# A fused decoder layer on one core: q and k stored on SyncE's queue, lambda multiplied in on GpSimd

## The chip, the cores and the metric

The kernel runs on one core of a Trainium2 chip. The metric is the device time in microseconds (us) of one execution, lower is better. The engines of the core run side by side and wait for each other by semaphores: TensorE (PE), VectorE (DVE), ScalarE (ACT), GpSimd (POOL), and SyncE (SP), which here only issues transfers. Each engine works through its own instructions in the order in which they stand. Transfers run on 16 DMA engines; GpSimd and SyncE issue them, each on a queue of its own.

## The reference, cut to what matters

A layer of a decoder over 2048 tokens of width 1024. One projection `z = rms_norm(x) @ w_in` gives the inputs of two kinds of heads: four of a gated recurrence (HGRN2), and four of differential attention. Attention is what the change touches:

```python
q = rms_norm(zq.reshape(shp), q_gain) * (DIFF_HEAD_DIM ** -0.5)
k = rms_norm(zk.reshape(shp), k_gain)
lam = exp(sum(lam_q1 * lam_k1)) - exp(sum(lam_q2 * lam_k2)) + lam_init
...
scores = jnp.einsum("bqhcd,bkhcd->bhcqk", qb, k)
probs = jax.nn.softmax(jnp.where(mask, scores, MASK_VALUE), axis=-1)
weights = probs[:, :, 0] - lam * probs[:, :, 1]
o = jnp.einsum("bhqk,bkhv->bqhv", weights, v)
```

Behind it come the output projection, a mixture of 16 experts and an embedding gate.

## The kernel before

The program is one list of instructions per engine with semaphores set by hand. Its parts in order are `project_in` (0 to 715 us in the profile), `recurrence` (to 891), `attention` (to 1313), then the output projection, the experts and the embedding.

`project_in` takes the tokens in 4 groups `g` of 512. In a group it forms 28 tiles of 128 x 512, one for each slot number `n`: four each of `zi`, `zq`, `zf` (in two halves), `zg`, `dq`, `dk` and `dv`. Each is 24 products of 128 x 512 on TensorE into one of 4 PSUM banks, and is then evicted into one of 6 tiles `st` by ScalarE or VectorE. All engines loop over `n` up to `final` and look up in tables what belongs to it: weights are split at `split_at`, pieces of work on a recurrence unit `u` (16 in all) stand at `phases`, and the tiles of q and k, called items `v` (32 in all, 8 in a group), have four later stages in `items`: stage 0 at `n + 1` (sums of squares), 1 at `n + 2` (scaling by VectorE, L714), 2 at `n + 4` (TensorE transposes, L814; ScalarE rounds to `in_hi`, L586; VectorE takes the rest as `in_lo`, L720), 3 at `n + 5` (`store_item`: both go to `qkT` in HBM).

`hi` and `lo` have two buffers each. ScalarE's `in_hi` of item `v` waits until both stores of item `v - 2` have landed:

```python
if v >= 2:
    act.wait_ge(qk_out[v % 2], v // 2 * 32)
act.activation(hi[:, v % 2], turned_item(v), ACT.Copy, scale=gcol[:, i:i + 1]).then_inc(c["qhi_ok"], 1)
```

GpSimd issues the stores of the evicted tiles (L460), of items (L465, L467) and of finished units (`decayed`, L495), and does arithmetic for the units between them (L475, L483, L490). SyncE issues the loads: weights (L395), x (L387), the inputs of units (L404, L410, L416), and behind all of these the first loads of the recurrence (`rec_ident`, `rec_qk`, `rec_masks`, `rec_v`). In the last group the units stand closer, so that they overlap the items. The recurrence takes 16 blocks `t` of 128 tokens; `rec_qk` of a block is 1.8 MB, with three buffers.

`attention` takes 64 rows of queries `G` (4 heads, 16 blocks of 128 queries), each against 1 to 4 chunks of 512 keys. For each chunk TensorE forms two sets of scores, VectorE takes the negated maxima (`att_nm`, L1350), ScalarE the exponentials (L1284). `coefficients(G)` on VectorE turns the sums into `coef`: one factor for the first set, one times `-lambda` for the second; `lamvec` holds 1 and `-lambda`. GpSimd multiplies the second set by its factor (L1260), VectorE combines both (L1385). In `coefficients`, `own(...)` gives an instruction a semaphore and waits for it.

## Time and profile before

| | us |
|---|---|
| median of 3 runs | 2711.02 (2710.98 to 2718.75) |
| the profiled execution | 2713.74 |
| its span | 2711.7 |
| busy: PE / DVE / ACT / POOL | 2491.8 / 1928.7 / 1653.3 / 706.9 |

The span goes from the first instruction to the last. Busy time is the time in which an engine's instructions ran; issuing a transfer counts a little on GpSimd's row (0.5 to 0.9 us each) and stands for SyncE under SPq. In the rows below a time in brackets, as `[8.04 <-DVE in_st L714]`, is the idle time of the engine ahead of that instruction and what ended it.

### The profile page before, as it was taken

What the parts mean: (1) busy time and instruction counts of PE and PEld (TensorE: products, weight loads), DVE (VectorE), ACT (ScalarE), POOL (GpSimd) and SP (SyncE); (2) the same over time, 40 slices, a digit from 0 to 9 for tenths busy, and PEclk for the clock granted to TensorE, in tenths of its full rate; (3) what the DMA queues carried; (4) which work ended last, traced back from release to release, by engine and by line L of the source; (5) the groups of instructions that cost most, each with busy time, mean ns of one, the idle gap of its engine ahead of it and who ended that gap; (6) DMA issues with size and microseconds to landing.
All of it is one profiled execution on the core that took longest, in us unless ns stands there. A gap on an engine that the chain in (4) does not pass through costs nothing.

```text
span 2711.7 us, 40182 instructions
## 1 busy us (share of the span) xinstructions
PE 2491.8 (92%) x12868; PEld 2086.1 (77%) x12868; DVE 1928.7 (71%) x2767; ACT 1653.3 (61%) x2798; POOL 706.9 (26%) x690
## 2 busy tenths in 40 slices
PE   6999999997687888888799969999999999998998
PEld 5887887886576677777688858888888888876886
DVE  3475756656566889889424479999999999995452
ACT  4657657465221678778322238888888888884441
POOL 0243343434222556556100021000000000002332
PEclk9999999998899999999899969999999999998999
DMA  5578786866898615600543264446564666114442
GB/s 183 191 201 258 225 243 220 226 217 208 253 303 248 121 25 105 121 13 9 185 148 144 89 233 143 159 147 247 178 225 149 245 240 248 62 39 156 148 137 88
DMA packets 206776, 459.61 MB, mean 169 GB/s; under 512 B 15792, under 2 KB 76336, under 8 KB 202288
## 3 DMA queue, kind: packets, MB, share of 16 engines
q1 hardware_dynamic: 139088, 291.05, 31.7%
q0 software_dynamic: 67552, 166.82, 20.6%
q8 instruction: 77, 1.26, 0.2%
q14 instruction: 59, 0.48, 0.1%
HBM read 328.25 MB, written 129.57 MB: 169 GB/s over the span
## 4 chain that ended last, share of the span: by engine, by line
PE 48%; issue 1%; DVE 1%; DMA 1%; POOL 0%; ACT 0%; SPq 0%; DVEq 0%; POOLq 0%
PE out_psM L1917 7%; PE moe_psG L2303 3%; PE moe_psG L2305 3%; PE moe_psG L2304 3%; PE moe_psU L2305 3%; PE moe_psU L2303 3%; PE moe_psU L2304 3%; PE moe_psY L2305 3%; PE moe_psY L2304 3%; PE moe_psY L2303 3%; PE ple_psG L2656 2%; PE ple_psG L2658 2%; PE ple_psG L2657 2%; PE moe_psT L2297 1%; PE out_psL L1936 1%
## 5 line engine op out<-in xcount | busy, mean ns | idle before, releaser
L2223 DVE TENSOR_TENSOR moe_wl<-moe_w,keep_wh 128x1024 fp32r<-128x1024 f32 x564 | 656.6, 1222 | 46.4 <-ACT keep_wh L2149 46.0
L2149 ACT ACTIVATE keep_wh<-moe_w 128x1024 fp32r (+1 forms) x564 | 565.5, 1053 | 61.5 <-PE moe_psU L2305 34.7
L1260 POOL TENSOR_SCALAR att_pr<-att_pr,att_coef 128x512 f32<-128x512 f32 (+3 forms) x160 | 236.2, 1488 | 156.9 <-DVE att_coef L1373 114.5
L837 PE MATMUL in_psM<-in_whi,in_hhi 128*128 128x512 f32 x640 | 257.6, 402 | 8.1 <-DVE in_wlo L678 6.1
L837 PE MATMUL in_psM<-in_whi,in_hlo 128*128 128x512 f32 x640 | 252.7, 395 | 0.0
L837 PE MATMUL in_psM<-in_wlo,in_hhi 128*128 128x512 f32 x640 | 252.5, 394 | 0.0
L678 DVE TENSOR_TENSOR in_wlo<-in_wraw,in_whi 128x2048 fp32r<-128x2048 f32 (+1 forms) x64 | 146.6, 2291 | 126.9 <-ACT in_whi L544 126.9
L1284 ACT ACTIVATE att_pr<-att_psS,att_nm 128x512 f32<-128x512 f32 (+3 forms) x320 | 196.4, 620 | 47.3 <-DVE att_nm L1350 44.4
L1350 DVE TENSOR_REDUCE att_nm<-att_psS 128x2 f32<-128x1024 f32 (+3 forms) x160 | 169.8, 1062 | 48.3 <-PE att_psS L1451 29.6
L1448 PE MATMUL att_psS<-att_khi,att_qs 128*128 128x512 f32 (+3 forms) x320 | 141.2, 442 | 40.4 <-ACT att_pr L1284 36.8
L2120 POOL DMA_INDIRECT moe_x<-xn_rows,keep_xidx x47 | 49.5, 1054 | 484.1 <-PE moe_psT L2297 473.0
L1474 PE MATMUL att_psO<-att_v,att_wT 128*128 128x128 f32 x1088 | 150.9, 281 | 9.6 <-ACT att_wT L1295 8.1
L2303 PE MATMUL moe_psG<-keep_wh,moe_xh 128*128 128x512 f32 x376 | 152.5, 406 | 3.7 <-DVE moe_xl L2233 3.7
L2303 PE MATMUL moe_psY<-keep_wh,moe_hTh 128*128 128x512 f32 x376 | 151.6, 403 | 3.9 <-DVE moe_wl L2223 3.9
L837 PEld LDWEIGHTS in_psM<-in_whi,in_hhi 128*128 128x128 f32 x640 | 122.7, 192 | 34.1 <-DVE in_wlo L678 7.4
L2305 PE MATMUL moe_psG<-keep_wh,moe_xl 128*128 128x512 f32 x376 | 148.0, 394 | 0.0
L2305 PE MATMUL moe_psY<-keep_wh,moe_hTl 128*128 128x512 f32 x376 | 148.0, 394 | 0.0
L2304 PE MATMUL moe_psY<-moe_wl,moe_hTh 128*128 128x512 f32 x376 | 147.9, 393 | 0.0
L2304 PE MATMUL moe_psG<-moe_wl,moe_xh 128*128 128x512 f32 x376 | 147.5, 392 | 0.0
L2305 PE MATMUL moe_psU<-keep_wh,moe_xl 128*128 128x512 f32 x376 | 146.4, 389 | 0.0
L2303 PE MATMUL moe_psU<-keep_wh,moe_xh 128*128 128x512 f32 x376 | 146.3, 389 | 0.0
L2304 PE MATMUL moe_psU<-moe_wl,moe_xh 128*128 128x512 f32 x376 | 146.3, 389 | 0.0
(328 smaller groups left out, 6175.6 us busy)
## 6 DMA issues: line engine op xcount, KB each, us to landing
in_wraw<-w_in SPq DMA_DIRECT2D x48, 1024.0 KB, 7.0
moe_w<-w_gate SPq DMA_DIRECT2D x16, 2048.0 KB, 10.5
moe_w<-w_up SPq DMA_DIRECT2D x16, 2048.0 KB, 15.4
moe_w<-w_down SPq DMA_DIRECT2D x16, 2048.0 KB, 21.1
decayed<-in_o POOLq DMA_DIRECT2D x16, 1796.0 KB, 9.0
rec_qk<-decayed SPq DMA_DIRECT2D x16, 1796.0 KB, 10.9
y_rows<-moe_y POOLq DMA_DIRECT2D x47, 512.0 KB, 4.3
tok<-in_st POOLq DMA_DIRECT2D x48, 256.0 KB, 4.5
```

The lines of the kernel that those rows point to most:

```text
L678: dve.tensor_tensor(wlo[:, S1 % 2, k0:k0 + KD // 2, 0:w], wraw[:, m % RAW, :, 0:w], whi[:, S1 % 2, k0:k0 + KD // 2, 0:w].bitcast(F32), ALU ...
L837: last = pe.matmul(out_, l, r, start=(k == 0 and i == 0), stop=(k == KD - 1 and i == 2))
L1260: pool.tensor_scalar(pr1[:, G % 3, cut], pr1[:, G % 3, cut], coef[:, G % 2, 1, j:j + 1], None, ALU.mult).then_inc(scaled, 1)
L1284: act.activation(dst[:, j * CK:j * CK + w], psS[n % 2][:, c, 0:w], ACT.Exp, bias=nm[:, G % 2, c, j:j + 1], accum_out=sums[:, G % 2, c, j:j ...
L1350: dve.tensor_reduce(nm[:, G % 2, :, j:j + 1], psS[n % 2][:, :, 0:w], AX.X, ALU.max, negate=True).then_inc(max_ok, 1)
L1474: last = pe.matmul(psO[G % 2][:, 0:P], wT[:, n % 2, k, :], front.v[h][:, t, :], start=(t == 0), stop=(t == i))
L1917: last = pe.matmul(psM[:, n], l[:, b, k], r[:, k, cut], start=(k == 0 and i == 0), stop=(k == KD - 1 and i == 2))
L2149: act.activation(wh[:, ring(t, n)], raw(n, slot), ACT.Copy).then_inc(wh_ok, 1)
L2223: dve.tensor_tensor(wl[:, ring(t, n)], raw(n, slot), wh[:, ring(t, n)].bitcast(F32), ALU.subtract).then_inc(wl_ok, 1)
L2303: pe.matmul(out, hi[:, b, k], wh[:, r, j], start=start, stop=False)
L2304: pe.matmul(out, hi[:, b, k], wl[:, r, j], start=False, stop=False)
L2305: return pe.matmul(out, lo[:, b, k], wh[:, r, j], start=False, stop=stop)
```

## The change

There are two parts. The stores of items move from GpSimd's list to SyncE's, at the same stage of `n`, ahead of a unit's loads and behind those of weights and x. Since SyncE can't convert types, `qkT` is declared as plain F32 and the tiles are stored as F32 words; the loads of `qkT` into `att_qs`, `att_khi` and `att_klo` stay on GpSimd. And `coef` no longer holds lambda: GpSimd multiplies by `coef` and by `lamvec[:, 1:2]` in one instruction, VectorE loses the product with `lamvec`, and in rows with one chunk the reciprocal writes `coef` itself, behind a wait for the combination of the row two before.

```diff
+            def store_item(v):
+                t, i, b = v // 8 * GT + v % GT, v // GT % 2, v % 2
+                sp.wait_ge(c["qhi_ok"], v + 1)
+                sp.dma_start(qkT[i, 0][:, :, t * P:(t + 1) * P], hi[:, b].bitcast(F32)).then_inc(qk_out[b], 16)
+                sp.wait_ge(c["qlo_ok"], v + 1)
+                sp.dma_start(qkT[i, 1][:, :, t * P:(t + 1) * P], lo[:, b].bitcast(F32)).then_inc(qk_out[b], 16)
...
                     if at_ - 6 == n:
                         load_x(t)
+                for stage, v in items.get(n, []):
+                    if stage == 3:
+                        store_item(v)
                 for u, p in phases.get(n, []):
                     if p == 0:
                         load_unit(u)
...
-            def store_item(v):
-                t, i, b = v // 8 * GT + v % GT, v // GT % 2, v % 2
-                pool.wait_ge(c["qhi_ok"], v + 1)
-                pool.dma_start(qkT[i, 0][:, :, t * P:(t + 1) * P], hi[:, b]).then_inc(qk_out[b], 16)
-                pool.wait_ge(c["qlo_ok"], v + 1)
-                pool.dma_start(qkT[i, 1][:, :, t * P:(t + 1) * P], lo[:, b]).then_inc(qk_out[b], 16)
...
-                for stage, v in items.get(n, []):
-                    if stage == 3:
-                        store_item(v)
                 for u, p in phases.get(n, []):
                     phase(u, p)
...
-                    pool.tensor_scalar(pr1[:, G % 3, cut], pr1[:, G % 3, cut], coef[:, G % 2, 1, j:j + 1], None,
-                                       ALU.mult).then_inc(scaled, 1)
+                    pool.tensor_scalar(pr1[:, G % 3, cut], pr1[:, G % 3, cut], coef[:, G % 2, 1, j:j + 1], lamvec[:, 1:2],
+                                       ALU.mult, ALU.mult).then_inc(scaled, 1)
...
                     own(dve.reciprocal(inv[:], tot[:]))
-                    own(dve.tensor_tensor(invl[:], inv[:], lamvec[:], ALU.mult))
                     dve.tensor_tensor(coef[:, u, :, 0:nj], ex[:, :, 0:nj],
-                                      invl[:].unsqueeze(2).to_broadcast([P, 2, nj]), ALU.mult).then_inc(stat_ok, 1)
+                                      inv[:].unsqueeze(2).to_broadcast([P, 2, nj]), ALU.mult).then_inc(stat_ok, 1)
                 else:
                     dve.wait_ge(exp_ok, upto(G, 4) * 2)
-                    own(dve.reciprocal(inv[:], sums[:, u, :, 0]))
-                    dve.tensor_tensor(coef[:, u, :, 0], inv[:], lamvec[:], ALU.mult).then_inc(stat_ok, 1)
+                    if G >= 2:
+                        dve.wait_ge(comb_ok, upto(G - 2, 4))
+                    dve.reciprocal(coef[:, u, :, 0], sums[:, u, :, 0]).then_inc(stat_ok, 1)
...
-    qkT = scratch("qkT", (2, 2, P, NH, S), F32R)
+    qkT = scratch("qkT", (2, 2, P, NH, S))
```

SyncE's order at the end of the projection, before: the loads of units 14 and 15, the branch into the recurrence, and its first loads.

```order
L404 DMA in_lf<-hgrn_f 128x512
L410 DMA in_km<-hgrn_k 128x512
L416 DMA in_q<-hgrn_q 128x512
L404 DMA in_lf<-hgrn_f 128x512
L410 DMA in_km<-hgrn_k 128x512
L416 DMA in_q<-hgrn_q 128x512
L923 UNCONDITIONAL_BRANCH
L950 DMA rec_ident<-ident 128x128
L935 DMA rec_qk<-decayed 128x4x898
L952 DMA rec_masks<-masks 128x640
L941 DMA rec_v<-tok 128x512
```

SyncE's order now, at the loads of unit 15: the two stores of item 24, the unit, the stores of item 25.

```order
L401 DMA qkT<-in_hi 512x1x128
L403 DMA qkT<-in_lo 512x1x128
L411 DMA in_lf<-hgrn_f 128x512
L417 DMA in_km<-hgrn_k 128x512
L423 DMA in_q<-hgrn_q 128x512
L401 DMA qkT<-in_hi 512x1x128
L403 DMA qkT<-in_lo 512x1x128
```

The stores of items 26 to 31 follow there in the same manner, and this is the end of that list: the stores of items 30 and 31, and the start of the recurrence.

```order
L401 DMA qkT<-in_hi 512x1x128
L403 DMA qkT<-in_lo 512x1x128
L401 DMA qkT<-in_hi 512x1x128
L403 DMA qkT<-in_lo 512x1x128
L923 UNCONDITIONAL_BRANCH
L950 DMA rec_ident<-ident 128x128
L935 DMA rec_qk<-decayed 128x4x898
L952 DMA rec_masks<-masks 128x640
L941 DMA rec_v<-tok 128x512
L954 DMA rec_gain<-hgrn_out_norm 128x128
L935 DMA rec_qk<-decayed 128x4x898 x2
```

So all stores of items but that of 24 stand behind the last unit's loads, and the first loads of the recurrence stand behind the last item's stores.

GpSimd's order in the same place, before: stores of items 25, 26, 27 and 28 among the work of units 14 and 15.

```order
L465 DMA qkT<-in_hi 512x1x128
L467 DMA qkT<-in_lo 512x1x128
L495 DMA decayed<-in_o 128x3592
L475 TENSOR_SCALAR in_km<-in_km,in_lbs 128x512
L465 DMA qkT<-in_hi 512x1x128
L467 DMA qkT<-in_lo 512x1x128
L460 DMA tok<-in_st 128x512
L465 DMA qkT<-in_hi 512x1x128
L467 DMA qkT<-in_lo 512x1x128
L483 TENSOR_TENSOR in_eH<-in_cum 128x512 x3
L460 DMA tok<-in_st 128x512
L465 DMA qkT<-in_hi 512x1x128
```

And now:

```order
L498 DMA decayed<-in_o 128x3592
L478 TENSOR_SCALAR in_km<-in_km,in_lbs 128x512
L470 DMA tok<-in_st 128x512
L486 TENSOR_TENSOR in_eH<-in_cum 128x512 x3
L470 DMA tok<-in_st 128x512
```

The rest of GpSimd's list keeps its order. In the file after the change the lines of the projection lie 3 to 10 further down; those of attention keep their numbers up to L1371.

## Rows read from the trace of the kernel before

**Rows 1.** Stages: start:end, length, busy (x instructions) of PE, PEld, DVE, ACT, POOL, then clock, DMA share, GB/s.
```profile
0.00:600.00 600.00, 572.98 (x2601) 473.72 (x2602) 349.93 (x386) 371.00 (x536) 192.22 (x236) 1.00 0.71 220
600.00:715.10 115.10, 82.43 (x345) 66.50 (x344) 65.06 (x88) 55.91 (x100) 49.79 (x52) 0.85 0.63 202
715.10:891.00 175.90, 132.71 (x1088) 125.52 (x1088) 121.46 (x249) 37.69 (x97) 39.15 (x48) 0.99 0.88 267
891.00:1313.00 422.00, 365.32 (x2400) 303.65 (x2400) 349.14 (x739) 317.07 (x962) 248.23 (x181) 0.96 0.31 64
```

**Rows 2.** Timeline of PE, 690 to 726 us: start, us, engine, line, operation [idle before].
```profile
690.33 1.12 PE L814 MATMUL in_psT<-in_ident,in_st 128*128 128x128 f32 x4 [8.04 <-DVE in_st L714]
699.75 0.66 PE L814 MATMUL in_psT<-in_ident,in_st 128*128 128x128 f32 x4 [1.44 <-DVE in_st L714]
...
715.11 3.46 PE L1131 MATMUL rec_psA<-rec_qk 128*128 128x128 f32 x16 [9.25 <-DVE in_lo L720]
...
725.60 1.11 PE L1149 MATMUL rec_psU<-rec_v,rec_kDT 128*128 128x128 f32 x8
```

**Rows 3.** Timeline of ACT, 667 to 714 us.
```profile
667.87 0.69 ACT L586 ACTIVATE in_hi<-in_psT,in_gcol 128x512 fp32r<-128x512 f32 x1 [3.52 <-DMA qkT<-in_lo]
...
688.21 0.69 ACT L586 ACTIVATE in_hi<-in_psT,in_gcol 128x512 fp32r<-128x512 f32 x1 [16.60 <-DMA qkT<-in_lo]
...
704.20 0.69 ACT L586 ACTIVATE in_hi<-in_psT,in_gcol 128x512 fp32r<-128x512 f32 x1 [4.98 <-DMA qkT<-in_lo]
713.28 0.69 ACT L586 ACTIVATE in_hi<-in_psT,in_gcol 128x512 fp32r<-128x512 f32 x1 [8.39 <-DMA qkT<-in_lo]
```

**Rows 4.** Timeline of POOL, 664 to 673 us.
```profile
664.35 0.78 POOL L467 DMA_DIRECT2D qkT<-in_lo  x1
667.24 0.55 POOL L495 DMA_DIRECT2D decayed<-in_o  x1 [2.10 <-DVE in_o L755]
...
672.71 0.78 POOL L467 DMA_DIRECT2D qkT<-in_lo  x1
```

**Rows 5.** Timeline of SP's queue, 666 to 672 us.
```profile
666.71 0.32 SPq L416 DMA_DIRECT2D in_q<-hgrn_q  x1
...
667.58 0.42 SPq L935 DMA_DIRECT2D rec_qk<-decayed  x1
...
671.67 43.55 SPq L935 DMA_DIRECT2D rec_qk<-decayed  x2
```

**Rows 6.** Transfers issued in 660 to 700 us: count, KB each, median us to landing.
```profile
qkT<-in_lo POOLq DMA_DIRECT2D x3, 256.0 KB, 3.4
...
rec_masks<-masks SPq DMA_DIRECT2D x1, 320.0 KB, 14.4
```

**Rows 7.** The tile `rec_qk`: its 16 loads.
```profile
DMA to landing us min/median/max: 8.5/10.9/17.4
```

**Rows 8.** Waits in 0 to 600 us: sum, times, longest.
```profile
ACT in_hi L586 <- DMA qkT<-in_lo: 55.6, 13, 6.0
```

**Rows 9.** The page's part 6: the weight loads of 1 MB.
```profile
in_wraw<-w_in SPq DMA_DIRECT2D x48, 1024.0 KB, 7.0
```

**Rows 10.** Timeline of DVE: `coef` of two rows of queries that follow each other.
```profile
1066.53 0.17 DVE L1373 TENSOR_TENSOR att_coef<-att_ex,att_invl 128x8 f32<-128x8 f32 x1
...
1075.02 0.17 DVE L1373 TENSOR_TENSOR att_coef<-att_ex,att_invl 128x8 f32<-128x8 f32 x1
```

**Rows 11.** Groups by line and shape: count | busy us, mean ns | idle before.
```profile
L1372 DVE TENSOR_TENSOR att_invl<-att_inv,att_lamvec 128x2 f32<-128x2 f32 x48 | 7.7, 160 | 1.6
...
L1260 POOL TENSOR_SCALAR att_pr<-att_pr,att_coef 128x512 f32<-128x512 f32 x112 | 185.1, 1663 | 119.1 <-DVE att_coef L1373 114.5 <-DVE att_coef L1378 4.7
L483 POOL TENSOR_TENSOR in_eH<-in_cum 128x512 f32<-128x512 f32 x48 | 62.3, 1364 | 29.0 <-DVE in_cum L732 28.9
...
L1260 POOL TENSOR_SCALAR att_pr<-att_pr,att_coef 128x128 f32<-128x128 f32 x16 | 12.6, 789 | 2.2 <-DVE att_coef L1378 2.2
```

**Rows 12.** The tile `att_psS` in 891 to 1313 us: who waited for it (us, times).
```profile
  DVE att_nm L1350: 46.1, 38
```

More of the change, by code:

```diff
@@ L113, in place_attention @@
         front.small = ([at.sb(n, [P, 2, 2, 4]) for n in ("nm", "sums")] + [at.sb("low", [P, 2])] +
-                       [at.sb(n, [P, 2, 4]) for n in ("dlt", "ex", "exs")] + [at.sb(n, [P, 2]) for n in ("tot", "inv", "invl")] +
+                       [at.sb(n, [P, 2, 4]) for n in ("dlt", "ex", "exs")] + [at.sb(n, [P, 2]) for n in ("tot", "inv")] +
                        [at.sb("coef", [P, 2, 2, 4])] + [at.sb(n, [P, 4]) for n in ("oss", "oln", "ors")])
@@ L1185, in attention @@
                                                          front.lamvec, front.eps)
-    nm, sums, low, dlt, ex, exs, tot, inv, invl, coef, oss, oln, ors = front.small
+    nm, sums, low, dlt, ex, exs, tot, inv, coef, oss, oln, ors = front.small
     qs, khi, klo, pr0, pr1, wT, o, osq = front.qs, front.khi, front.klo, front.pr0, front.pr1, front.wT, front.o, front.osq
```

## The prediction, made before the changed kernel ran

> **What bounds the kernel now.** Read first the table of stages, one row for a stretch of the span, with each engine's busy time. TensorE (PE) works nearly without a gap up to 600 us, then is idle for 33 of 115 us, and in attention (891 to 1313 us) it is busy 365 of 422 us beside VectorE (DVE) with 349 [rows 1]. Behind 1313 us no line that is touched runs, and I price that part at nothing.
>
> Next the timeline of 660 to 730 us, engine by engine, since the stores of q and k end there. TensorE stands 8.04 and 1.44 us before the transposes of items 30 and 31, and 9.25 us before the recurrence, so the last product ends at 705.9 [rows 2]. (An item is one 128 x 512 tile of q or k; 32 in all, 8 in a group.) The transposes wait for VectorE's scaling of the item, VectorE stands behind `in_lo`, this behind `in_hi` on ScalarE (ACT), and `in_hi` waits 3.52, 16.60, 4.98 and 8.39 us for a store of q or k to land [rows 3], because `hi` and `lo` have two buffers. The store that ended the longest wait was issued at 672.71 and landed at about 688. GpSimd (POOL) issued it late: its queue stood at the store of `decayed` (667.24, after 2.10 us of waiting) [rows 4]; then it crossed with two loads of `rec_qk`, issued on SyncE (SP) at 667.58 and 671.67 [rows 5]. So the end of the projection hangs on the path that is changed.
>
> Last attention. VectorE is waited for by ScalarE and so by TensorE; on it lie five small coefficient instructions in a row for each of 48 rows of queries with more than one chunk of keys, and two for each of 16 short rows. One row with four chunks takes 1075.02 - 1066.53 = 8.49 us [rows 10]. GpSimd has time to spare: a chunk of 512 takes it 1.66 us, four of them 6.7 of the 8.49 [rows 11].
>
> **The stores, part by part.** 64 issues leave GpSimd's queue and stand on SyncE's. In groups 0 to 2 this is worth nothing: ScalarE waits 55.6 us for these stores before 600 us [rows 8], but TensorE is busy 573 of 600 there [rows 1], since four PSUM banks and the stage numbers cover the delay. Without that cover each late store would cost TensorE its own delay.
>
> In the last group, walking the new order:
> - Store of item 25 now stands behind the three loads of unit 15, whose last was issued at 666.71 [rows 5]. So it goes at about 667.5 instead of about 664, 3.5 us later [rows 4]; `in_hi` of item 27 moves from 667.87 [rows 3] to about 672. TensorE needs what follows only at its transpose of item 29, which at 676 had nothing to wait for; I cost it at 0, with 2 us as the other end.
> - Store of item 26 goes at about 668.5 instead of 672. It no longer meets the two `rec_qk` loads of 1.8 MB, which stand behind all stores in the new order. In the stretch 660 to 700 the median store of these took 3.4 us to land [rows 6]; beside the `decayed` store I give it 7, so it lands at 676 and not 688. Every later item follows 8 to 12 us earlier, and the 8.04 and 1.44 us go: **9.5 us**. The last product ends at 696.4 instead of 705.9.
> - GpSimd's `in_eH` of unit 15 stands behind the store of an eviction that VectorE makes after `in_lo` of item 28; it moves up with it.
>
> **What it takes back.** The recurrence's first loads stand behind the last store on SyncE. Before, `rec_qk` of block 0 was issued at 667.58, some 47 us before its use [rows 2, 5]. Now it can go only when `in_lo` of item 31 is done, at about 691 (its transpose at 699.75 - 9.5, and 1 us), behind two stores and a small load: 693. Landing took 8.5 us at least, 10.9 in the median, 17.4 at most [rows 7]. With little beside it except the last `decayed` store I take 9: the recurrence starts at 702 instead of 715.1, **13 us earlier**, not the 18.7 that both waits would give. Ends: 18.7 (the load hidden after all) and 4 (17.4 us to land).
>
> Then blocks 1 and 2 and `v` of block 1 stand in one queue. Before, the product with that `v` ran at 725.60, 10.5 us after the first product of the recurrence [rows 2]. Now two loads of 1.8 MB and some 1.1 MB of small ones stand between the first block and that `v`. The `masks` load, 320 KB behind one `rec_qk`, took 14.4 us while the median store on GpSimd's queue took 3.4 [rows 6]: on one queue the small load waits for the large ones. At the mean of the recurrence, 267 GB/s [rows 1], the 4.7 MB take 17.6 us and `v` is 7 late. At the shortest landing, 1.8 MB in 8.5 us, of which I put 3.4 (a small store's time) to the start, they take 13 and it is 3 late. Since the last `decayed` store has ended by then, I go by the second: **3 us are given back**; ends 0 and 8. The three-deep ring of `qk` covers the rest. Front part: 13 - 3 = 10 us.
>
> The Trainium skill ("DMA: Bandwidth & Descriptors", section "Queues, rings and completion order") says that each DMA engine takes its rings in turn, packet by packet, and one ring in order. By this rule the stores lose the turn of their own that they had on GpSimd's queue; the row on `masks` agrees, and it is what the second rival below is made of.
>
> **Lambda.** VectorE loses one instruction in each of the 48 long rows (160 ns and 33 ns of gap, so 0.193) and one as small in each of the 16 short ones [rows 11]: 9.3 + 3.1 = 12.4 us. What of it reaches the end? VectorE waited for scores 38 times in the 64 rows of queries, 46.1 us [rows 12]. The 26 rows without such a wait pass their share on whole: 5.0 us. In the other 38 (7.4 us) the wait itself hangs on ScalarE's exponentials, which hang on VectorE; I take 40%, 3 us. **8 us**, ends 4 and 12.4. The new wait on `comb_ok` in a short row is for VectorE's own instruction, done before the maximum ahead of it: 0 to 0.1 us each, 16 times.
>
> GpSimd multiplies twice in one instruction now. No row shows two operations in one instruction there. Lower end: the same 1.66 us. Upper end: the second factor costs as much per column as everything does now, (1663 - 789) / 384 = 2.28 ns [rows 11], so 2.83 us for 512. I take nothing: a product of two whole tensors of 512 columns costs GpSimd 1.36 us, less than this scaling by one factor with its 1.66 [rows 11], so it is not the amount of data that this instruction is slow by; and only a price above (8.49 - 6.65) / 4 = 0.46 us a chunk is felt at all. The Trainium skill ("GPSIMD Engine Reference", "Elementwise — side-by-side cycle accounting") says that a loop with up to two operations per element is bound by its ports, which would make the second factor free. Its own speed for that, about one cycle, is not what this row shows (2.28 ns), so I take from it no number.
>
> **Sum.** The profiled execution took 2713.7 us (span 2711.7 and 2.0 around it). 2713.7 - 10 - 8 = 2695.7. The median of the runs is 2.7 below the profiled execution: **2693**.
>
> **Rivals.**
> 1. GpSimd becomes the bound of attention (the slower side). Place: the rows with four chunks. It decides from 2.12 us a chunk. At 2.4 us the 16 such rows cost 16 x (9.6 - 8.5) = 18 us, which eats both gains: about 2711 with VectorE's 8 gone. At the upper end of 2.83 us they cost 16 x (11.3 - 8.5) = 45 and the rows of three chunks some 10: 2701 + 55 = 2756. For it: the row shows no spare speed. Against: the instruction is already slow for one factor. Chance 10%.
> 2. Stores queue behind weight loads on SyncE in groups 0 to 2. One slot is 24 products and 4 small transposes; 2601 instructions took 573 us [rows 1], 0.22 each, so some 5.8 us, and two slots 11.6. A store, `in_hi` and `in_lo` must fit in them. A 1 MB load takes 7.0 us in the median to land [rows 9]. Were its whole time added to a store's 3.4 and the 1.5 of `in_hi` and `in_lo`, 11.9: just above the limit. Three loads a group stand among the stores; 1 to 3 us lost at each of 9 gives 9 to 27, so 2702 to 2720. Against: most of the 7.0 is start and shared time. Chance 8%.
> 3. The front gain is lost to the late first loads: landing after 17 us and 5 to 8 us behind in blocks 1 and 2. Front -1 to +4, so 2699 to 2704. Chance 16%.
> 4. VectorE's saving meets only waits: attention gives 0 to 2, so about 2700. Chance 10%.
>
> My own forecast, 12 to 26 us faster, has 56%, its own range 2685 to 2699. All told: faster by over 0.3% (below 2702.9; 0.3% is about what a measurement of this kernel can tell from no change) 0.77, made of 56, all of the fourth, 8 of the third and 3 of the others; same 0.13; slower 0.10. For 8 in 10 the range goes from 2680, where both parts give their upper ends, to 2706.
>
> **What would show it.** The waits of ScalarE's `in_hi` for a store behind 660 us fall from 33.5 us to under 10; TensorE's 8.04 us at item 30 is gone; the first product of the recurrence stands at 700 to 704, its wait now one for `rec_qk`; a wait for `rec_v` stands in block 1. GpSimd's scaling of 512 stays at 1.6 to 1.7 us, and attention takes 410 to 418 us, not 422. A scaling above 2.1 us, a recurrence that starts after 708, or gaps of TensorE in 100 to 600 us make me wrong.

## The result, and the profile after

| | us |
|---|---|
| median of the changed kernel, 12 runs | 2710.36 (2706.82 to 2716.17) |
| median of the kernel before on the same chip, 12 runs | 2715.38 (2710.26 to 2721.14) |
| ratio | 0.9983, 95% interval 0.9975 to 0.9991 |
| the profiled execution, and its span | 2716.17, 2714.5 |

The change makes the kernel 4.6 us faster (interval 2.4 to 6.8), where I had forecast 18: 2693 us, and 2680 to 2706 as the range, so the time lies outside it. It is a result within the 0.3% that I had called no change.

The profiled execution is 5.8 us above the median of the twelve. It is behind the profile before already at TensorE's transpose of item 24: 639.62 us here against 637.06. TensorE didn't wait longer up to there (26.8 us in all ahead of 630, 27.0 before), but worked more slowly behind two of its waits. The products from 28.5 us on take 0.63 us each until 34.2, and until 31.9 in the kernel before, and then 0.39; no moved store stands there yet, since the first store of an item goes only at 149 us. And behind a wait of 2.7 us in both, which ends at 263 us (262 before), the granted clock from 260 to 270 us is 0.83 here and 1.00 before. Whether the move has a part in this stays open: of the seven kernels of this text with the stores on SyncE, five profiles have this transpose at 639.6 to 640.6 and two at 636.8 and 637.1; of the seven with the stores on GpSimd, five have it at 636.7 to 637.1, the others at 638.4 and 641.7. So I read distances from that transpose (the reference point), and give both numbers where it matters. The stages, with the same edges as [rows 1]:

```profile
0.00:600.00 600.00, 573.25 (x2589) 473.67 (x2590) 343.94 (x386) 371.73 (x536) 164.51 (x188) 0.99 0.66 218
600.00:715.10 115.10, 84.67 (x363) 68.74 (x362) 69.20 (x93) 57.15 (x102) 40.53 (x40) 0.86 0.60 206
715.10:891.00 175.90, 129.99 (x1046) 122.90 (x1046) 111.51 (x232) 34.21 (x88) 35.41 (x42) 0.97 0.89 269
891.00:1313.00 422.00, 365.21 (x2440) 305.15 (x2438) 348.40 (x686) 314.72 (x967) 149.90 (x180) 0.97 0.32 65
```

TensorE is busy 2.2 us longer ahead of 715.1 and 2.7 us less behind it. The rows that follow show what that comes from: what the projection gains, the recurrence loses. In the last row GpSimd is busy 149.9 us where it was 248.2, which I had not forecast.

**The projection's end.** TensorE before the last transpose and into the recurrence, to be held against [rows 2]:

```profile
693.80 0.66 PE L814 MATMUL in_psT<-in_ident,in_st 128*128 128x128 f32 x4 [0.75 <-DVE in_st L714]
...
713.58 3.76 PE L1131 MATMUL rec_psA<-rec_qk 128*128 128x128 f32 x16 [13.66 <-DMA rec_qk<-decayed]
...
728.51 2.04 PE L1149 MATMUL rec_psU<-rec_v,rec_kDT 128*128 128x128 f32 x8 [3.92 <-DMA rec_v<-tok]
```

The last product ends at 713.58 - 13.66 = 699.9, 60.3 us behind the transpose of item 24; before it was 705.9, 68.8 behind. That is the gain of 8.5 us. But the recurrence doesn't start with it: it starts 13.66 us later, when `rec_qk` has landed. Its start is 74.0 behind the reference point where it was 78.1. ScalarE's `in_hi` behind 660 us, for [rows 3]:

```profile
678.90 0.69 ACT L586 ACTIVATE in_hi<-in_psT,in_gcol 128x512 fp32r<-128x512 f32 x1 [11.99 <-DMA qkT<-in_lo]
...
696.55 0.69 ACT L586 ACTIVATE in_hi<-in_psT,in_gcol 128x512 fp32r<-128x512 f32 x1 [3.07 <-DMA qkT<-in_lo]
```

Two waits for a store are left, 15.1 us in all, of 33.5. And SyncE's own list, for [rows 5]:

```profile
669.27 0.32 SPq L423 DMA_DIRECT2D in_q<-hgrn_q  x1
...
672.64 3.00 SPq L403 DMA_DIRECT2D qkT<-in_lo  x1
...
698.80 1.41 SPq L403 DMA_DIRECT2D qkT<-in_lo  x1
700.38 1.36 SPq L950 DMA_DIRECT2D rec_ident<-ident  x1
701.78 1.67 SPq L935 DMA_DIRECT2D rec_qk<-decayed  x1
703.49 2.06 SPq L952 DMA_DIRECT2D rec_masks<-masks  x1
705.59 1.26 SPq L941 DMA_DIRECT2D rec_v<-tok  x1
...
707.49 1.58 SPq L935 DMA_DIRECT2D rec_qk<-decayed  x2
709.12 2.67 SPq L947 DMA_DIRECT2D rec_g<-tok  x1
711.84 0.44 SPq L941 DMA_DIRECT2D rec_v<-tok  x1
```

`rec_qk` of block 0 goes at 701.8, behind the last store; it went at 667.58. The `rec_v` of the last row is that of block 1, behind 5.4 MB of `rec_qk`: it is issued at 711.84 and TensorE has it at 728.5.

**The recurrence's second block.** TensorE waits 3.92 us for this `rec_v` (row above). Its granted clock then is lower for a while. The windows of 10 us, with the columns of [rows 1], first before and then after:

```profile
720.00:730.00 10.00, 10.00 (x91) 10.00 (x90) 5.50 (x13) 2.06 (x5) 1.27 (x1) 1.00 1.27 370
730.00:740.00 10.00, 6.88 (x58) 6.43 (x57) 8.08 (x15) 1.18 (x4) 1.62 (x2) 1.00 0.83 325
```

```profile
720.00:730.00 10.00, 6.08 (x48) 5.92 (x48) 4.58 (x11) 1.32 (x3) 1.26 (x1) 0.88 1.03 404
730.00:740.00 10.00, 8.19 (x53) 7.84 (x52) 4.60 (x8) 1.71 (x5) 1.27 (x1) 0.78 0.49 160
```

The clock is 1.00 (2.4 GHz) throughout before, and 0.88 and 0.78 after, a mixture with the 1.2 GHz level. The eight products with `rec_v` take 2.04 us and took 1.11 [rows 2]. Once block 1's work is done SyncE can issue `rec_qk` of block 4. It did so 93.3 us behind the reference point (730.35) before, and 96.5 (736.07) after. The recurrence has started 4.1 us earlier and is 3.2 us behind at this load, so 7.3 us are given back: 3.9 are the wait, 2.8 the work from the eight products to this load (7.6 us, where it took 4.8), and 0.5 stand ahead of the wait.

**Attention.** The stores of its output, 16 of them from the first to the last, give its length without the pace of what stood ahead; before and after:

```profile
L1238 SPq DMA_DIRECT2D mix<-att_o x16: 359/360/371, 931.4 to 1307.3; - x16
```

```profile
L1238 SPq DMA_DIRECT2D mix<-att_o x16: 359/360/371, 941.4 to 1310.8; - x16
```

375.9 us before, 369.4 after: 6.5 us of gain. It starts 10.0 us later (7.4 from the reference point) and ends 3.5 later in this profile. Of these 7.4 us, 3.2 were there at `rec_qk` of block 4; the other 4.2 come in the blocks behind, where the next kernel, with the same code in the recurrence, doesn't lose them. The groups by shape, for [rows 11], and the waits for scores, for [rows 12]:

```profile
L1260 POOL TENSOR_SCALAR att_pr<-att_pr,att_coef,att_lamvec 128x512 f32<-128x512 f32 x112 | 99.6, 898 | 203.1 <-DVE att_coef L1372 196.7 <-DVE att_coef L1378 6.4
L1385 DVE SCALAR_TENSOR_TENSOR att_pr<-att_pr,att_coef 128x512 f32<-128x512 f32 x112 | 96.6, 876 | 0.6 <-POOL att_pr L1260 0.6
L1260 POOL TENSOR_SCALAR att_pr<-att_pr,att_coef,att_lamvec 128x128 f32<-128x128 f32 x16 | 13.3, 833 | 2.4 <-DVE att_coef L1378 2.0
```

```profile
  DVE att_nm L1350: 50.2, 39
```

GpSimd's scaling of 512 columns by two factors takes 898 ns; by one it took 1663. VectorE's combination (L1385) is slower for 512 columns, 876 ns where it was 797.

### The profile page after: what moved, and what is told of

Same layout as the page of the kernel before. It is cut to its first block, busy times and chain, and to the rows that moved or that the text cites. A ratio compares the mean times of both kernels' runs of the same rounds, so it can differ in the third digit from the quotient of the medians.

```text
span 2714.5 us, 40118 instructions
## 1 busy us (share of the span) xinstructions
PE 2491.4 (92%) x12868; PEld 2087.2 (77%) x12868; DVE 1916.1 (71%) x2703; ACT 1650.4 (61%) x2798; POOL 569.0 (21%) x626
## 4 chain that ended last, share of the span: by engine, by line
PE 47%; DVE 1%; issue 1%; ACT 1%; DMA 0%; SPq 0%; POOL 0%; ACTq 0%; DVEq 0%; POOLq 0%
PE out_psM L1917 6%; PE moe_psG L2303 3%; PE moe_psG L2305 3%; PE moe_psG L2304 3%; PE moe_psU L2305 3%; PE moe_psU L2304 3%; PE moe_psU L2303 3%; PE moe_psY L2305 3%; PE moe_psY L2304 3%; PE moe_psY L2303 3%; PE ple_psG L2656 2%; PE ple_psG L2658 2%; PE ple_psG L2657 2%; PE moe_psT L2297 1%; PE out_psL L1936 1%
## 5 line engine op out<-in xcount | busy, mean ns | idle before, releaser
L678 DVE TENSOR_TENSOR in_wlo<-in_wraw,in_whi 128x2048 fp32r<-128x2048 f32 (+1 forms) x64 | 136.0, 2125 | 124.5 <-ACT in_whi L544 124.4
L1260 POOL TENSOR_SCALAR att_pr<-att_pr,att_coef,att_lamvec 128x512 f32<-128x512 f32 (+3 forms) x160 | 138.5, 875 | 247.2 <-DVE att_coef L1372 196.7
## 6 DMA issues: line engine op xcount, KB each, us to landing
moe_w<-w_gate SPq DMA_DIRECT2D x16, 2048.0 KB, 10.6
```

The costliest lines, as they stand in the source:

```text
L1260: pool.tensor_scalar(pr1[:, G % 3, cut], pr1[:, G % 3, cut], coef[:, G % 2, 1, j:j + 1], lamvec[:, 1:2], ALU.mult, ALU.mult).then_inc(scal ...
```

## The experiments

Each kernel was timed against the kernel before, 11 or 12 times; the changed kernel with `rec_v` early, with the split order, with both orders together and with the interleaved order only 5 or 6 times. "Gain" is (1 - ratio) x 2715.5, with its 95% interval; a gain is positive when the kernel is faster than before.

### One part at a time

The changed kernel with lambda's code as before:

```diff
-                    pool.tensor_scalar(pr1[...], pr1[...], coef[:, G % 2, 1, j:j + 1], lamvec[:, 1:2],
-                                       ALU.mult, ALU.mult).then_inc(scaled, 1)
+                    pool.tensor_scalar(pr1[...], pr1[...], coef[:, G % 2, 1, j:j + 1], None,
+                                       ALU.mult).then_inc(scaled, 1)
...
+                    own(dve.tensor_tensor(invl[:], inv[:], lamvec[:], ALU.mult))
```

> The stores of q and k on SyncE's queue as plain words; lambda's code as before. Theory 1 (the projection gains, and the recurrence pays it back because its first loads of some 3.6 MB are issued behind the last stores, at 700 to 708 us instead of 667 to 672 us, into a stage that the transfers pace): last product of the projection ends about 8 us earlier than before, the recurrence starts 0 to 4 us earlier, its loads of rec_qk are issued 6 to 9 us later than before by block 13, and the whole is 2 to 5 us slower than before. Theory 2 (the stores' move is worth what I forecast for it, and it is attention that gains less): 5 to 10 us faster than before. Theory 3 (nothing of either reaches the end): within 1 us.

Measured: 2715.39 us, ratio 1.0001 (0.9990 to 1.0012), gain -0.3 (-3.3 to 2.7). The last transpose is at 693.80, the recurrence starts at 713.61, `rec_qk` of block 4 goes at 736.02: to a tenth the places of the changed kernel. The stores' move alone is worth nothing that these runs can tell. Theories 1 (2 to 5 us slower) and 3 (within 1) both reach into the interval; theory 2 doesn't. `rec_qk` of block 13 goes 6.2 us later than before (832.65 against 826.45), or 3.3 from the reference point. Attention's stores begin at 937.1, that is 2.8 us later than before from the reference point and not 7.4.

The kernel before with lambda's part alone (the same lines the other way round):

> Lambda as GpSimd's second factor and VectorE's product gone; the stores on GpSimd's queue as before. Theory 1 (attention's gain is whole and apart from the stores): 6 to 9 us faster than before, of it about 2 us in each head's stretch of 100 us; GpSimd's op of 512 columns near 0.9 us instead of 1.66 us. Theory 2 (the stores' move gives the 4.6 us that both together gained): within 2 us of before. If theory 1 holds, this kernel is also 2 to 5 us faster than the changed one.

Measured: 2709.27 us, ratio 0.9977 (0.9968 to 0.9986), gain 6.2 (3.8 to 8.7). Attention's stores:

```profile
L1238 SPq DMA_DIRECT2D mix<-att_o x16: 359/359/371, 931.3 to 1300.5; - x16
```

It begins where it began and takes 369.2 us instead of 375.9. So attention's gain is whole, and the 4.6 us of the two parts together are this one and about nothing from the other. That this kernel would be 2 to 5 us faster than the changed one isn't shown: 6.2 against 4.6 lies inside both intervals.

### Which half of lambda's part

Before, with a second factor of 1.0 on GpSimd and the product still on VectorE:

```diff
-                    pool.tensor_scalar(pr1[...], pr1[...], coef[:, G % 2, 1, j:j + 1], None,
-                                       ALU.mult).then_inc(scaled, 1)
+                    pool.tensor_scalar(pr1[...], pr1[...], coef[:, G % 2, 1, j:j + 1], lamvec[:, 0:1],
+                                       ALU.mult, ALU.mult).then_inc(scaled, 1)
```

> The kernel before, with a second factor of 1.0 (the first column of lamvec) on GpSimd's scaling; VectorE's product with lambda stays. GpSimd's op of 512 columns goes from 1.66 us to about 0.9 us, as in the changed kernel. Theory A (attention's gain is that of VectorE's missing operation and its wait in each row of queries, as I forecast): within 1.5 us of before. Theory B (attention's gain comes from the shorter scaling): 4 to 7 us faster than before.

Measured: 2714.97 us, ratio 0.9994 (0.9986 to 1.0003), gain 1.6 (-0.8 to 3.8). The scaling takes 898 ns, and the length of attention is 1316.5 - 940.5 = 376.0 us, that of before:

```profile
L1260 POOL TENSOR_SCALAR att_pr<-att_pr,att_coef,att_lamvec 128x512 f32<-128x512 f32 x112 | 99.6, 898 | 209.5 <-DVE att_coef L1373 202.5 <-DVE att_coef L1378 7.0
```

The other half, VectorE's product gone, in the long rows and in the short ones, and one factor on GpSimd. This kernel leaves minus lambda out of its result.

```diff
-                    own(dve.tensor_tensor(invl[:], inv[:], lamvec[:], ALU.mult))
...
-                    own(dve.reciprocal(inv[:], sums[:, u, :, 0]))
-                    dve.tensor_tensor(coef[:, u, :, 0], inv[:], lamvec[:], ALU.mult).then_inc(stat_ok, 1)
+                    if G >= 2:
+                        dve.wait_ge(comb_ok, upto(G - 2, 4))
+                    dve.reciprocal(coef[:, u, :, 0], sums[:, u, :, 0]).then_inc(stat_ok, 1)
```

> The kernel before, with VectorE's product with lambda taken out and GpSimd's scaling left at one factor; minus lambda is thereby left out of the result. GpSimd's op of 512 columns stays at 1.66 us. Theory A: 5 to 8 us faster than before. Theory B: 0 to 2 us faster than before. If both kernels gain about half, the two are terms of one sum.

Measured: 2711.26 us, ratio 0.9985 (0.9976 to 0.9993), gain 4.1 (1.9 to 6.5). The scaling stays near its old price, and the stores of attention go from 933.4 to 1303.2, 369.8 us:

```profile
L1260 POOL TENSOR_SCALAR att_pr<-att_pr,att_coef 128x512 f32<-128x512 f32 x112 | 178.4, 1604 | 123.1 <-DVE att_coef L1372 119.0 <-DVE att_coef L1378 4.1
```

By the length of attention, six of the 6.7 us come with VectorE's product and none of them with the faster scaling. The times agree less sharply: 4.1 us is under the 5 to 8 of theory A, and its interval just touches the 0 to 2 of theory B. Theory A holds by the length of the stage, which is 376.0 us with the faster scaling alone and 369.8 with the product alone gone. The 86 us that GpSimd is freed of at 512 columns (185.1 [rows 11] against 99.6) only lengthen its own waits.

### The first loads of the recurrence

The kernel before, its stores on GpSimd, with the first loads of the recurrence held back by a wait for `in_lo` of item 30 (`last_but_one`):

```diff
             front.x_done(sp)
+            front.last_but_one(sp)
             sp.dma_start(ident[:], ident_in).then_inc(ident_in_, 16)
             load_qk(0)
```

> The kernel before, with one wait more: SyncE issues the recurrence's first loads (identity, rec_qk of block 0, masks, v, gain, rec_qk of block 1) only once in_lo of the last item but one is written, at about 705 us instead of 667 to 672 us. Nothing else moves. Theory 1: the recurrence starts 2 to 6 us later than before (its first product some 13 us behind the issue of rec_qk), rec_qk of block 13 is issued 10 to 16 us later, and the whole is 8 to 15 us slower than before, since these 3.6 MB at 270 GB/s are 13 us of a stage that the transfers fill. Rival (the first loads' time is only their landing, and the recurrence catches up): 0 to 4 us slower.

(These loads are 4.3 MB by the profile's sizes, 2 x 1796 KB and 704 KB of small ones. The 3.6 MB of the expectations are the two `rec_qk` alone.)

Measured: 2715.97 us, ratio 0.9999 (0.9990 to 1.0008), gain 0.3 (-2.2 to 2.7). The rival is right on the time and theory 1 is wrong: 27 us later, these loads cost nothing. The reason isn't that the recurrence catches up; it is in the timelines of ScalarE and TensorE:

```profile
676.98 0.69 ACT L587 ACTIVATE in_hi<-in_psT,in_gcol 128x512 fp32r<-128x512 f32 x1 [5.79 <-DMA qkT<-in_lo]
...
692.99 0.69 ACT L587 ACTIVATE in_hi<-in_psT,in_gcol 128x512 fp32r<-128x512 f32 x1 [4.97 <-DMA qkT<-in_lo]
712.51 0.69 ACT L587 ACTIVATE in_hi<-in_psT,in_gcol 128x512 fp32r<-128x512 f32 x1 [18.83 <-DMA qkT<-in_lo]
```

```profile
688.54 0.66 PE L815 MATMUL in_psT<-in_ident,in_st 128*128 128x128 f32 x4 [0.77 <-DVE in_st L715]
...
714.34 3.63 PE L1133 MATMUL rec_psA<-rec_qk 128*128 128x128 f32 x16 [19.66 <-DVE in_lo L721]
```

The wait of 16.60 us of [rows 3] is 5.79 here, and the last transpose stands at 688.5 instead of 699.75. So some 11 of those 16.6 us came from the loads that crossed the store of item 26. But then the loads, issued from 695, cross the store of item 29: `in_hi` of item 31 waits 18.83 us, and the recurrence starts at 714.3, as before. The collision has moved, not gone.

The changed kernel, all first loads ahead of the last six items' stores on SyncE (`FIRST_LATE` is 26, and `late_stores` calls `store_item` for items 26 to 31):

```diff
                 for stage, v in items.get(n, []):
-                    if stage == 3:
+                    if stage == 3 and v < FIRST_LATE:
                         store_item(v)
...
             load_qk(1)
+            front.late_stores()
             for t in range(NT):
```

> The changed kernel, with the recurrence's first loads (identity to rec_qk of block 1) issued on SyncE's queue ahead of the stores of the last six items (26 to 31), which follow behind them. Theory 1 (the loads' lateness is what gave the gain back): the loads are issued at about 670 us again, the recurrence starts at about 702 to 708 us and its blocks are 8 to 12 us ahead of the changed kernel's; the whole is 6 to 10 us faster than the changed kernel, 11 to 15 us faster than before. Rival (stores behind 3.6 MB of loads in one queue): item 26's stores land 10 us or more after their issue, ScalarE waits that long at in_hi of item 28, the projection ends where the kernel before ended it or later, and the whole is within 3 us of the changed kernel.

Measured: 2709.40 us, ratio 0.9979 (0.9970 to 0.9987), gain 5.7 (3.5 to 8.1), so 1 us better than the changed kernel, inside the noise. The rival is right on the time and on the waits: `in_hi` waits 12.12 and 11.79 us, as the stores of item 26 stand behind 4.3 MB in one queue. The recurrence still starts at 712.05, ahead of the changed kernel, and then loses it:

```profile
712.05 2.02 PE L1135 MATMUL rec_psA<-rec_qk 128*128 128x128 f32 x16 [0.94 <-PE in_psM L840]
...
727.42 2.05 PE L1153 MATMUL rec_psU<-rec_v,rec_kDT 128*128 128x128 f32 x8 [5.68 <-DMA rec_v<-tok]
```

`rec_v` of block 1 stands behind `rec_qk` of block 2, which waits in the program until the projection's products are done (it goes at 711.96, and this `rec_v` at 715.72). Nothing in the program holds back the `rec_v` itself at that point. This gave the next theory: the early start is lost to the order of the loads around it.

### The order of rec_v and rec_qk

The changed kernel, `rec_v` of block 1 behind that of block 0:

```diff
             load_v(0)
+            load_v(1)
             sp.dma_start(gain[:], out_norm.broadcast_to([P, P])).then_inc(gain_in, 16)
             load_qk(1)
...
-                if has(t + 1):
+                if t and has(t + 1):
                     load_v(t + 1)
```

> The changed kernel, with rec_v of block 1 loaded right behind rec_v of block 0, ahead of rec_qk of blocks 1 and 2 and of rec_g, instead of behind them. Theory 1 (the recurrence's second block waits for rec_v, 4 us, and TensorE then works some 4 us at the lower clock, 3 us more; this is where the projection's gain went): no wait for rec_v at block 1, its first products at about 728 us instead of 734 us, rec_qk of block 15 issued 5 to 7 us earlier, the whole 5 to 7 us faster than the changed kernel. Rival (the recurrence goes by the bytes that have to come, whatever their order): block 1 then waits for rec_qk instead, and the whole is within 2 us of the changed kernel.

Measured: 2703.69 us, ratio 0.9960 (0.9947 to 0.9973), gain 10.9 (7.3 to 14.4), so 6 us better than the changed kernel. TensorE:

```profile
713.55 3.68 PE L1132 MATMUL rec_psA<-rec_qk 128*128 128x128 f32 x16 [13.72 <-DMA rec_qk<-decayed]
...
724.64 1.11 PE L1150 MATMUL rec_psU<-rec_v,rec_kDT 128*128 128x128 f32 x8
...
727.38 1.95 PE L1132 MATMUL rec_psA<-rec_qk 128*128 128x128 f32 x16
```

The start is the changed kernel's (713.6), the wait and the low clock behind it are gone, and `rec_qk` of block 4 goes at 729.39 instead of 736.07. That is the step of 6.7 us. Theory 1 holds at block 1 and by the times. How much of the step lasts is less clear: `rec_qk` of block 15 goes at 853.20, 6.1 us ahead of the changed kernel (859.27), but only 3.1 ahead of the kernel with the stores alone (856.27), which had lost the same time at block 1.

The same two lines in the kernel before, where block 1 didn't wait:

> The kernel before, with rec_v of block 1 loaded right behind rec_v of block 0. In it block 1 does not wait for rec_v (its update stands at 725.6 us with no wait). Theory (the wait for rec_v of block 1 comes from the changed kernel's late first loads, so that only there its order pays): within 1.5 us of before. Rival (an earlier rec_v is worth 5 us in either kernel, and says nothing of the change): 3 us or more faster.

Measured: 2710.87 us, ratio 0.9986 (0.9975 to 0.9997), gain 3.8 (0.8 to 6.8). By its middle this is what the rival said (3 us or more), and the interval reaches down to the other expectation too (within 1.5). The profile doesn't explain it by what was changed. `rec_qk` of block 4 goes 92.6 us behind the transpose of item 24, 93.3 before. The recurrence ends no earlier, and attention, which wasn't touched, is 3.7 us shorter in this profile (933.1 to 1305.3). So a part of the 6 us above may be of the same unexplained kind. The wait and the slow products that the timeline shows at block 1 are not of it: this kernel didn't have them to lose.

The changed kernel, `rec_v` of block 1 early, and 2.7 MB (identity, `rec_qk` of block 0, masks, both `rec_v`) ahead of the last six stores, the rest behind them:

```diff
             load_qk(0)
             sp.dma_start(masks[:], masks_in).then_inc(consts_in, 16)
             load_v(0)
+            load_v(1)
+            front.late_stores()
             sp.dma_start(gain[:], out_norm.broadcast_to([P, P])).then_inc(gain_in, 16)
             load_qk(1)
```

> The changed kernel, with identity, rec_qk of block 0, masks and rec_v of blocks 0 and 1 (2.7 MB) issued ahead of the stores of the last six items, and gain and rec_qk of block 1 behind them. Theory 1: item 26's stores wait some 8 us behind these loads, the projection ends near 705 us, the recurrence starts with it and not at 713.6 us, block 1 does not wait for rec_v, rec_qk of block 15 is issued at 846 to 850 us, and the whole is 8 to 12 us faster than the changed kernel. Rival (bytes decide, not their order): within 3 us of the changed kernel.

Measured: 2706.71 us, ratio 0.9966 (0.9953 to 0.9979), gain 9.2 (5.7 to 12.8). That is 4.6 us better than the changed kernel, half of what theory 1 gave, and by the intervals the rival's 3 us aren't excluded. The recurrence starts at 703.25, 10 us earlier, straight behind the projection, and then stands for the next thing that was put last:

```profile
703.25 2.02 PE L1136 MATMUL rec_psA<-rec_qk 128*128 128x128 f32 x16 [0.95 <-PE in_psM L840]
...
718.11 3.58 PE L1136 MATMUL rec_psA<-rec_qk 128*128 128x128 f32 x16 [8.29 <-DMA rec_qk<-decayed]
```

Both orders together (all 4.3 MB and `rec_v` of block 1 ahead of the last six stores):

> The changed kernel with both orders: all the recurrence's first loads (identity to rec_qk of block 1, 4.3 MB) ahead of the stores of the last six items, and rec_v of block 1 behind rec_v of block 0. Of the two kernels that it joins, the first had its recurrence start at 712 us and wait 5.7 us for rec_v at block 1. Theory (that wait and the lower clock behind it are all that kept the early start from paying): block 1's first products at about 725 us, rec_qk of block 15 issued 5 to 7 us earlier than in the kernel with the first loads alone, the whole 5 to 8 us faster than it, and 2 to 4 us faster than the one with rec_v alone. Rival (a recurrence that starts earlier waits later for its transfers): as fast as the one with rec_v alone, within 1.5 us.

Measured: 2705.03 us, ratio 0.9961 (0.9946 to 0.9976), gain 10.6 (6.5 to 14.7). By the times the rival holds (as fast as `rec_v` alone), by the profile the theory does: start 711.34, `rec_qk` of block 4 at 725.62, of block 15 at 846.92, 6.3 us ahead of the kernel with `rec_v` alone, and its span is 2700.3 against 2707.6. Six runs that spread over 9 us don't settle it.

The split order, with `rec_qk` of block 1 moved between the stores of items 28 and 29:

```diff
             load_v(1)
-            front.late_stores()
+            front.late_stores(26, 29)
             sp.dma_start(gain[:], out_norm.broadcast_to([P, P])).then_inc(gain_in, 16)
             load_qk(1)
+            front.late_stores(29, 32)
```

> As the kernel with the split loads (2.7 MB ahead of the last six items' stores), but with gain and rec_qk of block 1 (1.9 MB) behind the stores of item 28 instead of item 31. With the split loads the recurrence started at 703.3 us and then waited 8.3 us for rec_qk of block 1. Theory (the wait for rec_qk of block 1 took the early start away): the start moves to 705 to 709 us, the wait goes to under 2 us, rec_qk of block 15 is issued 4 to 6 us earlier than with the split loads, the whole 4 to 6 us faster than it. Rival (an earlier start is given back in any order, since the blocks behind wait for their transfers): within 1.5 us of the split loads.

Measured: **2696.94 us**, ratio 0.9930 (0.9916 to 0.9943), gain 19.0 (15.5 to 22.8). It is the best kernel here, about 14 us faster than the changed one and 10 us faster than the split order, where 4 to 6 were expected. (In its profile 2.8 us of the distance to the changed one stand already at the reference point, 636.80 against 639.62.) Neither wait is left:

```profile
703.58 2.02 PE L1137 MATMUL rec_psA<-rec_qk 128*128 128x128 f32 x16 [0.94 <-PE in_psM L840]
...
713.11 1.12 PE L1155 MATMUL rec_psU<-rec_v,rec_kDT 128*128 128x128 f32 x8
...
715.85 1.95 PE L1137 MATMUL rec_psA<-rec_qk 128*128 128x128 f32 x16
```

and attention's stores begin at 921.3, where the kernel before has 931.4:

```profile
L1244 SPq DMA_DIRECT2D mix<-att_o x16: 359/360/371, 921.3 to 1290.5; - x16
```

10.1 us from the front part (9.8 from the reference point) and 6.7 from attention make 16.8 of the 19.

### Is the stores' move needed at all?

The kernel with lambda's part alone, stores on GpSimd, and the same order of loads (`item_split` waits for `in_lo` of item 28, and the loop leaves out `rec_v` of block 1 as above):

```diff
             load_v(0)
+            load_v(1)
+            front.item_split(sp, 28)
             sp.dma_start(gain[:], out_norm.broadcast_to([P, P])).then_inc(gain_in, 16)
             load_qk(1)
```

> The kernel with lambda's change alone (stores on GpSimd's queue as before), with rec_v of block 1 behind rec_v of block 0, and with gain and rec_qk of block 1 held back on SyncE until in_lo of item 28 is written: the order of loads of the interleaved kernel without the move of the stores. Theory 1 (what counts is when the recurrence's loads are issued, and the stores' queue is worth next to nothing): within 3 us of the interleaved kernel, 15 to 20 us faster than before, the recurrence starts at 703 to 708 us. Theory 2 (GpSimd issues the last stores late, and that is worth the 8 us or so of the projection's end that I forecast): the last item's halves are stored and split 5 us or more later, the recurrence starts at 709 us or later, and the whole is 5 to 10 us slower than the interleaved kernel.

Measured: 2711.92 us, ratio 0.9986 (0.9977 to 0.9995), gain 3.8 (1.4 to 6.2), 15 us slower than its sister with the stores on SyncE. Theory 2 holds in kind, though it had only 5 to 10 us. ScalarE and GpSimd at the projection's end:

```profile
684.60 0.69 ACT L587 ACTIVATE in_hi<-in_psT,in_gcol 128x512 fp32r<-128x512 f32 x1 [13.11 <-DMA qkT<-in_lo]
...
697.37 0.69 ACT L587 ACTIVATE in_hi<-in_psT,in_gcol 128x512 fp32r<-128x512 f32 x1 [3.25 <-DMA qkT<-in_lo]
...
712.99 0.69 ACT L587 ACTIVATE in_hi<-in_psT,in_gcol 128x512 fp32r<-128x512 f32 x1 [8.38 <-DMA qkT<-in_lo]
```

```profile
672.54 0.78 POOL L468 DMA_DIRECT2D qkT<-in_lo  x1
688.16 0.56 POOL L461 DMA_DIRECT2D tok<-in_st  x1 [14.84 <-DVE in_st L704]
...
701.14 2.31 POOL L491 TENSOR_TENSOR in_o<-in_km,in_eH 128x256 f32<-128x256 f32 x3
704.03 0.59 POOL L496 DMA_DIRECT2D decayed<-in_o  x1 [0.59 <-POOL in_o L491]
706.30 0.55 POOL L461 DMA_DIRECT2D tok<-in_st  x1 [1.67 <-DVE in_st L704]
706.84 0.76 POOL L466 DMA_DIRECT2D qkT<-in_hi  x1
```

At 712.99 ScalarE waits for the stores of item 29. Its `in_hi` is of 697.37 and its `in_lo` follows at once, but its stores go only from 706.84, since they stand on GpSimd behind `in_o`, the store of `decayed` and an eviction's store. The recurrence starts at 714.8 in this order, at 703.6 with the stores on SyncE. Of these 11.2 us, 5.3 are the projection's last product (707.9 against 702.6) and 5.9 the wait for the last `in_lo` behind it. So the move does what it is worth only together with the order of the loads, and that order only together with the move.

## Why the prediction was wrong, point by point

- **What bounds the projection's end: right.** The projection's end hangs on the waits of `in_hi` for stores: with the same order of loads the recurrence starts 11 us later when GpSimd issues them. That the crossing loads lengthened the 16.60 us was right too; they made some 11 us of it.
- **Item 27 at 672, cost 0: wrong in size, right in cost.** The store of item 25 went at 670.2, or 667.6 from the reference point, as I had it. But its landing took 8.7 us, where it had taken 3.5; `in_hi` of item 27 stood at 678.9 with a wait of 11.99, not at 672. It cost TensorE 2.12 us at its transpose of item 29, the other end that I had given (2).
- **The projection's last product 9.5 us earlier: right, 8.5.** I had 696.4; it is 699.9, or 697.4 from the reference point.
- **The first load at 693, the start at 702, 13 us earlier: this step failed.** The first load of `rec_qk` went at 701.8. Of the 8.8 us, 2.6 are the late reference point, 1.0 the projection's end, 4.0 the way from the last transpose to the end of its `in_lo`, and 1.2 SyncE, which took 1.4 us each for the store and the identity ahead of `rec_qk`. I had let `in_lo` end 1 us behind the transpose, as if its buffer were free; it ended 5.0 us behind it (698.8), after a wait for the store of item 29 and a copy of VectorE's that stood ahead of it. Landing took 11.8 us, not 9. The recurrence starts 4.1 us earlier from the reference point (1.5 by the clock of the profile). I had that as the lower end of the term, 4. So the last store was late, and with it every load that the change had put behind it.
- **3 us given back in block 1: wrong, 7.3.** The mechanism was there: `rec_v` of block 1 behind two loads of 1.8 MB. Its wait is 3.9 us as counted. What I left out is what follows the wait, TensorE's lower clock: 2.04 us for the eight products that took 1.11, and the outputs behind them, 2.8 us in all. The upper end was 8.
- Together the front part was forecast at 10 us of gain, 13 less 3. It measured 4.1 less 7.3, so 3.2 us lost at `rec_qk` of block 4, and by the times of the stores alone -0.3 (-3.3 to 2.7). The kernel with the interleaved loads gives the 10: attention begins 10.1 us earlier in it.
- **Attention 8: right in mechanism, a little large.** 6.7 by the length of attention, 6.2 (3.8 to 8.7) by the times. VectorE's product is the cause. How the gain divides over rows with and without a wait for scores wasn't measured; these waits went from 46.1 [rows 12] to 50.2 us.
- **GpSimd's second factor at nothing: right in effect, wrong in price.** I had bounded it by 1.66 and 2.83 us; it is 0.90, outside both. Nothing hung on it, as VectorE and not GpSimd paces attention, but my upper end gave a rival 10% that it didn't deserve. That rival's times don't fit each other either: at 2.4 us a chunk I added 18 us to 2693, which still holds VectorE's 8; without these it is 2719 and not 2711.
- **Groups 0 to 2 at nothing: right as to waits.** TensorE is busy 573.25 us of the first 600, and 572.98 before [rows 1]; the waits of `in_hi` there fell from 55.6 [rows 8] to 27.5 us without effect. The second rival didn't come. The 2.56 us at the reference point are slower work behind TensorE's own waits, and what sets them is open.
- **The third rival** (the front gain lost to late first loads) is what happened. It had 16%, and I priced its front part at -1 to +4, which holds the -0.3 of the times. It had the landing at 17 us, though, and that took 11.8: what was late was the issue of the loads and `rec_v`. The time that I gave it, 2699 to 2704, took the whole 8 us of attention and a base that was low: the kernel before had 2711.0 in its three runs and 2715.4 in the twelve beside the changed one.
- The Trainium skill ("DMA: Bandwidth & Descriptors", "Queues, rings and completion order") says that on each DMA engine a ring's descriptors are taken in order. The trace agrees: a 256 KB load behind two of 1796 KB was issued at 711.84 and had landed only at 728.5. I used the rule for the 3 us, and not to ask what an order costs that puts small, early data last.

What I took for one gain was two places in a chain. A projection that ends earlier is worth nothing until the loads behind it come earlier too, and the change put them behind the very stores that it sped up.

## What to carry to other kernels

When stores move to the queue that also preloads the next stage, list what stood behind them there: each preload now waits for the last store, and a transfer that had 47 us of slack is on the path. Put the loads between the stores in the order in which the next stage needs them, the small ones first; here that order was worth 14 us and the move without it nothing. And after a wait of a few us price TensorE's lower clock too: here a wait of 3.9 us cost 2.8 more behind it.

## What the runs showed of the hardware that was not expected

- GpSimd's multiplication of 128 x 512 by one factor per partition takes 1663 ns, and by two factors in one instruction 898 ns; for 128 x 128 it is 789 and 833 ns. That is 2.28 ns a column with one factor and 0.17 with two. Four in a row of 512 columns take 6.3 to 6.9 us by one factor and 3.2 to 3.3 by two. The factor may be 1.0 (the kernel with the second factor alone). Whoever has a scaling by one factor on GpSimd's path can try a second one of 1.0.
- VectorE's combination of 512 columns takes 876 ns in the changed kernel and 797 ns before; with the second factor alone it is 883 ns, with the product alone gone 842. For 384 columns it falls instead, from 851 to 658 ns. What sets it stays open.
- SyncE's issue of a transfer takes 0.3 to 0.5 us in most rows, and 1.3 to 3.0 in some rows where several transfers stand just ahead of it (672.64, 3.00 us; 709.12, 2.67 us); with 4.3 MB of loads ahead of the stores one store's issue takes 6.26 us (683.47). On a path of several issues, as here ahead of `rec_qk`, it counts.
- The recurrence's length from the same front differs by up to 4 us between profiles of kernels that are alike up to there, and attention's by 3.7 in one. What sets this stays open.
